# Seven products of weight sums for two of three row groups in the experts' gate and up, with down split in two

### Which function is being tuned?

```python
def swiglu(x, w_gate, w_up, w_down):
    return (jax.nn.silu(x @ w_gate) * (x @ w_up)) @ w_down

def moe_swiglu(x, w_router, w_gate, w_up, w_down):
    logits = (x @ w_router).astype(jnp.float32)
    top_val, top_idx = lax.top_k(logits, TOP_K_EXPERTS)      # 2 of 8
    gate = jax.nn.softmax(top_val, axis=-1)
    ...
    for e in range(N_EXPERTS):                               # 8
        out = out + combine[..., e:e + 1] * swiglu(x, w_gate[e], w_up[e], w_down[e])
    return out
```

### What does the change do?

For two of the three row groups, gate and up are computed by seven products in the place of eight: rows in two halves, the contraction in two halves, the width in two halves (Winograd's form). The third row group keeps its plain products, and so does the whole first half of the first expert. VectorE makes four sums of each piece of weights (into one of two tiles `T_set`), four sums of the rows per expert, and four joining sums per phase out of PSUM. The products of a piece are 176 columns wide for the seven, and 352 for the third group. Down of a half is done one half later, in two pieces: one between that later half's gate and up, one after its up. The loads follow this order; their number and size stay. The gate, up and down weights are packed in another order on the host.

```diff
+    HALVES = [(e, half) for e in range(NE) for half in range(2)]
+    ORDER = []
+    for h, (e, half) in enumerate(HALVES):
+        before = HALVES[h - 1]
+        for kind, down in (("gate", "down_a"), ("up", "down_b")):
+            ORDER.append((kind, e, half))
+            if h:
+                ORDER.append((down, *before))
+    ORDER += [("down_a", LAST, 1), ("down_b", LAST, 1)]
...
+        def seven_products(blk, phase):
...
+            for j in range(KC // 2):
+                k = SETS.index((phase, j))
+                T = T_set[k % 2]
+                w = four_blocks(phase, j)
+                start = j == 0
+                pe.wait_ge(T_ok, T_at(blk, k, 3))
+                four_columns(BANK_B, 0, sums[0][:, j], T[:, 0], start)
+                four_columns(BANK_B, FV, sums[2][:, j], T[:, 1], False)
+                four_columns(BANK_A, FV, sums[1][:, j], T[:, 2], start)
+                four_columns(BANK_C, FV, rows[:, 4 + j, two], T[:, 3], start).then_inc(gu_mm, 1)
+                pe.wait_ge(*piece_at(blk, (*phase, j)))
+                four_columns(BANK_1, 0, rows[:, j, one], w[:, 0, 0], start)
+                four_columns(BANK_A, 0, rows[:, 4 + j, one], w[:, 1, 0], False)
+                last = four_columns(BANK_C, 0, sums[3][:, j], w[:, 1, 1], False)
...
+                for a in range(2):
+                    for c in range(4):
+                        last = mm(bk[BANK_G][32 * c:32 * c + 32, 0:2 * FV].rearrange("p (n w) -> p n w", n=2),
+                                  rows[:, j + 4 * a, third], w[:, a, :, FV * c:FV * c + FV],
+                                  start=j == 0 and a == 0, stop=True, skip_group_check=True)
+                last.then_inc(piece_use, 1)
...
+            seven_products(blk, ("gate", e, half))
+            if half and e:
+                pe.wait_ge(ye_ok, blk * (LAST + 2) + e)
+            narrow(blk, ("down_a", *before))
+            pe.wait_ge(silu_ok, act_done(blk, ("gate", e, half), "g2"))
+            pe.wait_ge(joined_ok, joined(blk, ("gate", e, half), "C12_C21"))
+            seven_products(blk, ("up", e, half))
+            narrow(blk, ("down_b", *before))
...
+        def set_of_sums(blk, phase, j):
...
+            dve.wait_ge(*piece_at(blk, (*phase, j)))
+            first_two = w[:, 0].rearrange("p n w -> p (n w)").rearrange("p (n w) -> p n w", n=2)
+            V.tensor_tensor(T[:, 0:2], w[:, :, 1], first_two, ALU.subtract).then_inc(T_ok, 1)
+            dve.wait_ge(T_ok, T_at(blk, k, 1))
+            V.tensor_tensor(T[:, 2], T[:, 1], w[:, 0, 0], ALU.add).then_inc(T_ok, 1)
+            dve.wait_ge(T_ok, T_at(blk, k, 2))
+            V.tensor_tensor(T[:, 3], w[:, 1, 0], T[:, 2], ALU.subtract).then_inc(T_ok, 1)
...
+        def last_rows(blk):
+
+            gives(blk, LAST).then_inc(pick_ok, 1)
+            rows_in(blk, 0, 6)
```

More of the change, by code:

```diff
@@ L50 @@
 FQ = FH // 4
+FW = FH // 2
+FV = FW // 4
+MIDDLE = 5
 NM = FQ // 32
@@ L191, in expert_pairs @@
     gate, up, down = (np.asarray(inputs[f"moe_{n}"])[0] for n in ("gate", "up", "down"))
-    wide = lambda w: w.reshape(NE, KC // 2, 2, P, 2, FH).transpose(4, 0, 1, 3, 2, 5)
+    places = (11 * (32 * np.arange(4)[:, None, None] + np.arange(32)) + np.arange(11)[:, None]).reshape(4, 2 * FV)
+    order = np.stack([places[:, FV * n:FV * n + FV] for n in range(2)], 0).reshape(-1)
     low = down.reshape(NE, 2, P, KC // 2, 2 * FH).transpose(1, 0, 3, 2, 4)
@@ L195, in expert_pairs @@
     for half in range(2):
-        packed[:, 2 * half] = wide(gate)[half].reshape(NE, KC // 2, P, 2 * FH)
-        packed[:, 2 * half + 1] = wide(up)[half].reshape(NE, KC // 2, P, 2 * FH)
+        for i, w in enumerate((gate, up)):
+            w = w[:, :, FH * half + order].reshape(NE, 2, KC // 2, P, FH)
+            packed[:, 2 * half + i] = w.transpose(0, 2, 3, 1, 4).reshape(NE, KC // 2, P, 2 * FH)
         packed[:, 4 + half] = low[half]
+    middle = packed[:, 4:6, 1:3].transpose(0, 1, 3, 2, 4).reshape(NE, 2, P, 4 * FH)
+    at = MIDDLE * D - 2 * FH
+    shared = middle[..., at:at + D].reshape(NE, 2, P, 4, 2, P).swapaxes(3, 4).reshape(NE, 2, P, D)
+    middle[..., at:at + D] = shared
+    packed[:, 4:6, 1:3] = middle.reshape(NE, 2, P, 2, 2 * FH).transpose(0, 1, 3, 2, 4)
     return packed
@@ L423, in build @@
     place[0] = arena
-    hidT = sbt("hidT", [P, 2, 3, FQ])
-    hp = sbt("hp", [P, 3, FQ])
+    hidT = sbt("hidT", [P, 3, FQ])
+    later_sums = [sbt(f"later_sum{i}", [P, KC // 2, 32]) for i in range(4)]
+    place[0] = starts["hidT"] + 2 * 4 * 3 * FQ
+    up_rows = sbt("up_rows", [P, 3, FQ])
     sg2 = sbt("sg2", [P, 3, FQ])
     pick = sbt("pick", [P, 3, CAP])
-    xe = sbt("xe", [P, KC, CAP])
+    first_sums = [sbt(f"token_sum{i}", [P, KC // 2, 32], at=at_) for i, at_ in
+                  enumerate((starts["cst"] + 4 * COL["ones"][0], *(starts["pick"] + 512 * i for i in range(3))))]
+    token_sum = (first_sums, later_sums)
+    place[0] = starts["pick"] + 3 * 512
+    xe0 = sbt("xe0", [P, KC, CAP])
     ye = sbt("ye", [CAP, D])
@@ L438, in build @@
     w_rt = sbt("w_rt", [P, KC, NE], at=starts["cst"] + 4 * (COL["causal"][1] - KC * NE))
-    gain_f = sbt("gain_f", [P, D], at=starts["cst"] + 4 * COL["cos"][0])
-    assert COL["cos"][0] + D <= COL["causal"][1] - KC * NE
+    gain_f = sbt("gain_f", [P, D], at=starts["xr"])
+    xe1 = sbt("xe1", [P, KC, CAP], at=starts["xr"] + 2 * 4 * D)
+    xe = (xe0, xe1)
+    row_gain = sbt("row_gain", [P, KC])
+    T_set = [sbt(f"T_set{i}", [P, 4, FW], at=at_) for i, at_ in
+             enumerate((starts["xT"], starts["cst"] + 4 * COL["slots"][1]))]
+    assert ends["T_set1"] <= starts["xT"] and ends["T_set0"] <= starts["gT"]
     lg = sbt("lg", [P, 3, NE])
@@ new lines, in build @@
+    ORDER = []
[6 more added lines that the diff above has]
+    ORDER += [("down_a", LAST, 1), ("down_b", LAST, 1)]
+    LOADS = []
+    for kind, e, half in ORDER:
+        for j in {"down_a": (0, 1), "down_b": (2, 3)}.get(kind, range(KC // 2)):
+            LOADS.append(("down" if kind.startswith("down") else kind, e, half, j))
@@ new lines, in build @@
+    BUFFERS = 3 * KC // 2
+    LOADS_B = len(LOADS)
+    load_of = {load: n for n, load in enumerate(LOADS)}
+    assert LOADS_B == 6 * NE * (KC // 2) and LOADS_B % BUFFERS == 0
+    PLAIN = ((0, 0),)
+    PLAIN_BANKS = {"gate": (0, 1, 2), "up": (3, 5, 6)}
+    BANK_A, BANK_B, BANK_C, BANK_1, BANK_G = range(5)
+    SUMMED = [phase for phase in ORDER if phase[0] in ("gate", "up") and phase[1:] not in PLAIN]
+    SETS = [(phase, j) for phase in SUMMED for j in range(KC // 2)]
+    gu_of, act_of, joined_of = {}, {}, {}
@@ new lines, in build @@
+    for kind, e, half in ORDER:
+        if kind.startswith("down"):
+            continue
+        plain = (e, half) in PLAIN
+        for name in ("g0", "g1") if plain else ("T0", "T1", "T2", "T3", "pairs"):
+            gu_of[kind, e, half, name] = len(gu_of) + 1
+    for e, half in HALVES:
+        plain = (e, half) in PLAIN
+        for kind in ("gate", "up"):
+            for name in ("g0", "g1", "g2") if plain else ("P1", "g2"):
+                act_of[kind, e, half, name] = len(act_of) + 1
+            if kind == "gate" and not plain:
+                act_of[kind, e, half, "silu"] = len(act_of) + 1
@@ new lines, in build @@
+    for e, half in ((0, 0), *HALVES[1:]):
+        for kind in ("gate", "up"):
+            if (e, half) not in PLAIN:
+                for name in ("C11_U2", "U4_U3", "C22", "C12_C21"):
+                    joined_of[kind, e, half, name] = len(joined_of) + 1
+        joined_of["hp", e, half] = len(joined_of) + 1
+    GU_B, ACT_B, JOINED_B, T_B = len(gu_of), len(act_of), len(joined_of), 3 * len(SETS)
+    T_at = lambda blk, k, n: blk * T_B + (3 * k + n)
+    gu_done = lambda blk, phase, name: blk * GU_B + (GU_N + gu_of[(*phase, name)])
@@ new lines, in build, with used, buffer_at, piece_at @@
+    act_done = lambda blk, phase, name: blk * ACT_B + (PAIRS + act_of[(*phase, name)])
+    joined = lambda blk, phase, name: blk * JOINED_B + joined_of[(*phase, name)]
+    hidden_before = lambda blk, e, half: blk * (2 * NE) + (PAIRS + 2 * e + half)
+    def used(blk, load):
+        return piece_use, blk * LOADS_B + (DOWN_USES + load_of[load] + 1)
+    def buffer_at(n):
+        return (2, 0, 1)[n % BUFFERS // 4], n % 4
+    def piece_at(blk, load):
+        n = load_of[load]
+        part, i = buffer_at(n)
+        landed_, base, step = piece_in(part, 2 * i)
+        return landed_, blk * (LOADS_B // BUFFERS * step) + (base + step * (n // BUFFERS + 1))
@@ L625, in weights, with buffer_of, four_blocks @@
+    def buffer_of(load):
+        part, i = buffer_at(load_of[load])
+        return parts[part][:, 2 * FH * i:2 * FH * (i + 1)]
+    def four_blocks(phase, j):
+        return buffer_of((*phase, j)).rearrange("p (a n w) -> p a n w", a=2, n=2)
     def weights(pe, n):
@@ L811, in _ @@
         with sp.Fori(0, n_blocks) as blk:
-            for n in range(0, 6 * KC * NE, 2):
-                if n == KC:
```

(228 more changed lines are left out.)

135 lines of the change are left out of this document (60 added, 75 removed).

### Where does the old version spend its time?

The page is one execution under the profiler, slowest core; times in us unless marked ns, Lnnn a source line. Parts: engine busy times, 40 slices in busy tenths (PEclk is TensorE's granted clock), DMA queues, the critical chain, the costliest instruction groups (busy, mean ns, idle before and its releaser), DMA issues.

```text
span 1409.1 us, 39392 instructions
## 1 busy us (share of the span) xinstructions
PE 1358.8 (96%) x17916; PEld 983.9 (70%) x17916; DVE 613.5 (44%) x1245; ACT 242.1 (17%) x566; POOL 225.8 (16%) x276
## 2 busy tenths in 40 slices
PE   7899999999999999888999999999999999999997
PEld 5667899999997778776545656566565665656563
DVE  3599378777639377746243112120131202212143
ACT  3144121111015212414200000101000010000102
POOL 5147003221000524162020000000000000000010
PEclk9999999999999999999999999999999999999999
DMA  9553054433453400117979999999999999999981
GB/s 378 185 191 120 1 201 161 156 145 120 165 180 92 126 25 3 63 37 295 366 275 394 405 422 409 422 422 409 423 400 423 404 418 422 402 423 414 420 352 51
DMA packets 58369, 377.61 MB, mean 268 GB/s; under 512 B 8896, under 2 KB 9888, under 8 KB 33371
## 3 DMA queue, kind: packets, MB, share of 16 engines
q1 hardware_dynamic: 50064, 353.75, 63.0%
q0 software_dynamic: 4832, 17.17, 3.3%
q10 hardware_dynamic: 3306, 4.17, 0.8%
HBM read 367.15 MB, written 7.91 MB: 266 GB/s over the span
## 4 chain that ended last, share of the span: by engine, by line
PE 89%; DVE 6%; ACT 3%; issue 1%; DMA 0%; SPq 0%; DVEq 0%
PE bk L1812 32%; PE bk L1829 16%; PE bk L842 10%; PE bk L1099 10%; PE bk L1724 2%; PE bk L1047 2%; PE bk L1384 1%; DVE left L2456 1%; DVE tops L2454 1%; PE bk L1305 1%; PE bk L1266 1%; PE bk L1258 1%; PE bk L1250 1%; PE bk L1240 1%; PE bk L1232 1%
## 5 line engine op out<-in xcount | busy, mean ns | idle before, releaser
L1812 PE MATMUL bk<-part,xe 128*32 128x352 f32 x6144 | 459.1, 459 | 1.7 <-DVE xe L3008 1.7
L1812 PEld LDWEIGHTS bk<-part,xe 128*32 128x32 f32 x6144 | 260.5, 110 | 195.3 <-issue 136.6
L1829 PE MATMUL bk<-part,hidT 128*32 128x256 f32 x4224 | 232.6, 379 | 0.0
L1829 PEld LDWEIGHTS bk<-part,hidT 128*32 128x32 f32 x4224 | 152.1, 110 | 77.7 <-issue 1.3
L3077 DVE TENSOR_TENSOR hp<-sg,bk 128x352 f32<-128x352 f32 x48 | 37.2, 774 | 364.3 <-PE bk L1812 364.3
L842 PE MATMUL bk<-xg,ring 128*128 128x288 f32 x336 | 87.1, 417 | 10.0 <-DMA ring<-in_weights 8.4
L842 PE MATMUL bk<-mx,ring 128*128 128x288 f32 x384 | 96.2, 409 | 0.0
L842 PEld LDWEIGHTS bk<-mx,ring 128*128 128x128 f32 x384 | 72.0, 190 | 20.4 <-issue 0.8
L3103 DVE COPY ye<-bk 32x256 f32<-32x256 f32 x48 | 20.3, 422 | 150.9 <-PE bk L1829 150.2
L842 PEld LDWEIGHTS bk<-xg,ring 128*128 128x128 f32 x336 | 64.3, 194 | 29.0 <-issue 9.0
L3356 POOL TENSOR_TENSOR free_rows<-row_ss 128x1 f32 x7 | 5.4, 770 | 472.0 <-DVE xe L3018 447.1
(11 more groups left out here) (604 smaller groups left out, 1642.1 us busy)
## 6 DMA issues: line engine op xcount, KB each, us to landing
part<-in_experts SPq DMA_DIRECT2D x192, 1408.0 KB, 16.8
ring<-in_weights SPq DMA_DIRECT2D x121, 512.0 KB, 5.8
ro<-in_weights SPq DMA_DIRECT2D x8, 512.0 KB, 9.1
expert_rows<-ye ACTq DMA_DIRECT2D x7, 384.0 KB, 8.6
Ss<-in_states SPq DMA_DIRECT2D x1, 2048.0 KB, 7.5
out_wkv_sample<-Ss SPq DMA_DIRECT2D x8, 256.0 KB, 2.8
cst<-in_consts SPq DMA_DIRECT2D x1, 1341.0 KB
xT<-in_xT SPq DMA_DIRECT2D x2, 576.0 KB, 4.1
```

Of the source, the lines that this page charges most:

```text
L1812: last = mm(banks[g][32 * c:32 * c + 32, 0:FQ], xe[:, k, 32 * g:32 * g + 32], parts[PART_OF[ph]][:, FH * k + FQ * c:FH * k + FQ * c + FQ], ...
L1829: last = mm(down_bk[g // 2][32 * q:32 * q + 32, 256 * (g % 2):256 * (g % 2) + 256], hidT[:, half, g, 32 * m:32 * m + 32], parts[PART_OF[ph ...
```

### How fast was the old version?

| what | value |
|---|---|
| time, median of 3 runs | 1411.79 us |
| span of the profiled execution | 1409.1 us |
| PE busy | 1358.8 us (96%) |
| DVE busy | 613.5 us (44%) |
| ACT busy | 242.1 us (17%) |
| DMA, HBM read and written | 367.15 MB, 7.91 MB |
| experts' products on PE, first and last start | 710.4 to 1394.5 us |
| loads of the experts' weights, first and last issue | 656.9 to 1351.6 us |

### What was expected?

TensorE set the end; 31 us less products, under 1 us given back by down, would leave the weights' stream as the limit, saving about 16 us. Forecast 1396 us, between 1383 and 1408.

### Faster or slower?

Run time went up by 0.74%.

| what | before | after |
|---|---|---|
| time, median of 20 runs each | 1411.18 us | 1421.92 us |
| span of the profiled execution | 1409.1 us | 1422.2 us |
| start of the first experts' product | 710.4 us | 711.9 us |
| start of the last experts' product | 1394.5 us | 1402.9 us |
| from there to the end | 14.6 us | 19.3 us |

The change made the kernel slower: the ratio is 1.0074, with a 95% interval of 1.0061 to 1.0088. Of the 13.1 us between the two profiled spans, the later start of the experts' stage accounts for 1.4 us, the experts' products for 6.9 us (691.0 against 684.1 us from the first start to the last), and the end for 4.7 us.

The account below looks back on a forecast made before the run.

Parts of the forecast that it names:

- TensorE's work falls by some 30 us: Experts' gate and up: a piece costs 3.33 us in the place of 3.59, removing 31 us over 120 pieces.
- TensorE would be done by 1365, so that the stream of weights becomes the limit and down ends near 1376 to 1380: End of the experts' stage: TensorE finishes before its last weights land near 1370; about 16 us saved.
- The stream's end: Last expert weights: the stream stops at about 1370, with TensorE's last down step ending 25 us behind the last landing.
- VectorE has room: Experts' stage: sums over 1408 columns take some 1.75 us against 3.33 us of products; VectorE busy 16 us in 100.
- VectorE's order keeps TensorE waiting in each phase, the way given to a slower kernel: Experts' 30 phases: in-order VectorE waits cost some 2 us each, 60 us, giving about 1440 us; chance of slower 0.13.
- The end stays some 14 us, a little more: Final sums after down: some 14 us, a little more because the gathered rows are added in one go.

### Why was the prediction wrong?

The main cause of the slower time: TensorE's instructions come in blocks of 256, and with the seven products gate and up use up a block in 5.8 us (9.6 before), while beside the full stream of weights the next one takes some 6.3 us to come. TensorE then stands still at the edge between two blocks. The 51 resulting gaps in the experts' stage sum to 31.2 us. With half of the weights' bytes no such gap is left, and the stage takes 654.6 us; with all of them it takes 691.0, and before the change it took 684.1. So the 29.5 us that the seven products save are outweighed by 36.4 us, and 34.7 of these arise at the gaps or within 20 products of one. The end takes 4.7 us more besides.

- **TensorE's work falls by some 30 us: right.** The prediction put a piece at 3.33 us in the place of 3.59, 31 us less over 120 pieces. An undisturbed piece took 3.27 us. With half of the weights' bytes, where no block came late, the experts' products took 654.6 us from first start to last, against 684.1 before: 29.5 us less.
- **TensorE would be done by 1365, so that the stream of weights becomes the limit and down ends near 1376 to 1380: wrong.** This is the step that failed. It took TensorE's time for the time of its products alone and put the arrival of its instructions at nothing. A piece now takes 72 products, as the trace counts them, in the place of 48, and less time, which could be counted ahead: TensorE went from 1501 to 1998 products in 100 us, and the prediction looked only at their columns. TensorE began its last expert's product at 1402.9, while the weights had all landed by 1375.2; the piece that it began at 1371.6 had landed at 1350.9. So it wasn't held up by the stream's landings. The full stream did cost the gain, in another way: by making the blocks of instructions late. The stream's end was misread too. The DMA share of 0.53 over 1360 to 1380 was taken for a full stream up to about 1370, but it was about half a share from 1366 on (0.47 in 1374 to 1376), with the last weights at 1377.4; down ended 17.5 us behind them and not 25. That the stream would end at nearly the same time as before was right, 1375.2 against 1377.4.
- **It needs both the instructions and the stream.** The kernel before with each gate and up product issued as two of half the width, and nothing else changed, took 1498.1 us, with 56 gaps at the edges of blocks, 80.3 us in all. The changed kernel with half of the weights' bytes took 1383.7 us, with no such gap. The kernel before with half of the bytes took 1410.5 us, and with all of them 1412.3: without the higher rate of instructions the stream costs it nothing.
- **VectorE has room: the size was off, the verdict held.** The prediction put the sums for one piece of weights at 1.75 us, for 1408 columns in all. They took 1614 + 892 + 892 ns = 3.4 us in reality, since the first of the three instructions alone covers 1408 columns and the others 704 each. That is nearly twice the estimate, and VectorE was busy for 84 us in 100. But TensorE lost only some 1.5 us to late sums, in three gaps at the start of the stage, and with each sum cut to 8 columns the kernel still took 1424.2 us.
- **VectorE's order keeps TensorE waiting in each phase, the way given to a slower kernel: not what happened.** The kernel became slower, but by late instructions.
- **The end stays some 14 us, a little more: too small.** It took 19.3 us in the place of 14.6. The gathered rows are now fetched only from 1379 on (1343 before) and added after the last turn of the hidden rows, so VectorE's copies of the last result start 1.6 us after down's end, where they started at once. TensorE stood still for 3.0 us meanwhile, and from 1407.3 to 1414.1 its granted clock was 0.5 of full speed (1.2 in the place of 2.4 GHz), so that the last 36 products took 950 ns each on average where they took 597.

The end of the kernel after, as stretches (down's end to the first scattered product, then the scattered products):

```profile
1403.20:1406.20 3.00, 0.05 (x4) 0.00 (x0) 2.90 (x6) 2.72 (x7) 0.00 (x0) 1.00 0.00 0
1406.20:1414.50 8.30, 7.92 (x36) 1.64 (x36) 4.09 (x8) 3.19 (x6) 2.36 (x1) 0.59 0.00 1
```

The third number from the right is the mean granted clock, 0.59 in the second line. Before, all of these products ran at 1.00, after an idle time of 1.5 us.

What stays open: whether it is the amount of weights queued, the size of their packets, or that the DMA engines are busy at all times, which makes a block late. With half of the bytes the packets were halved too. With at most two loads outstanding, the amount queued and the DMA share fell together, and TensorE waited for landings by way of the sums. The Trainium skill, page "DMA: Bandwidth & Descriptors", section "Queues, rings and completion order", says that a DMA engine goes round its queues a packet at a time; no run here shows the order within an engine. It also stays open whether the full stream, which ended at 1375.2, would have become the limit had the blocks been in time, since the run without late blocks had half of the stream.

### What carries over to other kernels?

A change that cuts TensorE's work by making its products narrower raises its rate of instructions: divide the array time of 256 instructions (products and weight loads) and compare it with the pace at which blocks arrive while the stream of data runs. Here the 9.6 us of a block of 352-column products hid the arrival of the next one. The 5.8 us of the seven products, and the 4.98 us of 176-column products alone, did not, beside a stream at a DMA share of 1.01 and 0.95. The sign is idle time put down to "issue" that returns after some 128 products or a multiple of that. A run with half of the stream's bytes, in which every wait of the program stays, tells it from those waits.

### What did the runs show of the hardware?

- A block of TensorE's instructions (16,384 bytes on the instruction queue) can be late. Beside the full stream the changed kernel resumed 6.1 to 7.2 us after the last resumption where two late blocks followed each other. In the kernel before with its gate and up products cut in two this was 5.1 to 7.0 us (median 6.3 of 38), for 4.98 us of work.
- The packet itself takes only 1.07 us. TensorE resumes 1.2 to 1.6 us after it has landed, and in the 51 gaps the next packet started 2.4 to 4.7 us after that (median 3.8).
- With the stream at 225 GB/s (DMA share 0.72) the blocks of the changed kernel come in time, at a work of 5.8 us each.
- A stream with at most two loads of 1408 KB outstanding reached 340 GB/s, against 411 GB/s where a load was issued as soon as its buffer was free.
